# The last stage of a two-block transformer kernel: how expert selection is spread over row steps, when tile 0's queries are turned, and where the closing norms stand

## The edit

The selection is given a target number of steps that follows the count of `u` rows: 1.5 steps per `u` row, 24 `u` rows ahead, at most 3 steps a row, and the 24-step turns of tile 0's part are counted in. Tile 0's four groups of queries are each transposed in the turn after their own product rather than after the next group's, so that part has 8 turns at its end where it had 5. The closing norm of tiles 0 to 2 is cut into pieces that stand 2 to 14 row steps behind the last `v` row; tile 3's pieces stay together. Its sums are kept in PSUM in place of an SBUF buffer. GpSimd waits for a selection once per head (`u`) or once per two heads (`v`), where it waited ahead of every gather.

```diff
                     b = bank(t, PBANKS[p], tl.A, "qt", p, c)
                     mm_tok(t, b, h, 8, w, 512, 0).then_inc(*tl.P.step("qt", p, c))
                     done(w_name("w_pq", p), c, tl.P)
-                    if c:
-                        queries_turned(t, c - 1)
-                        asked.append((p, c - 1))
+                    yield
+                    queries_turned(t, c)
+                    asked.append((p, c))
                     yield
                 else:
                     for f in range(4):
...
                             done(w_name("w_pq", p), c, tl.P)
                             asked.append((p, c))
                         yield
-            if p == 0:
-                queries_turned(t, 3)
-                asked.append((0, 3))
-                yield
-
         def queries_turned(t, c):
             t.wait_ge(*tl.A.at("qt", 0, c))
             b = bank(t, PBANKS[0], tl.A, "q", 0, c)
...
                 if p == 0:
                     a.wait_ge(*tl.P.at("qt", p, c))
                     a.activation(QP0[c], PS[:, held(tl.A, "qt", p, c), :], ACT.Copy).then_inc(*tl.A.step("qt", p, c))
-                    if c:
-                        queries_kept(a, c - 1)
-                        asked.append((p, c - 1))
+                    yield
+                    queries_kept(a, c)
+                    asked.append((p, c))
                     yield
                 else:
                     for f in range(4 * c, 4 * c + 4):
...
                         if f % 4 == 3:
                             asked.append((p, c))
                         yield
-            if p == 0:
-                queries_kept(a, 3)
-                asked.append((0, 3))
-                yield
-
         def queries_kept(a, c):
             a.wait_ge(*tl.P.at("q", 0, c))
             a.activation(QP0[c], PS[:, held(tl.A, "q", 0, c), :], ACT.Copy).then_inc(*tl.A.step("q", 0, c))
...
         WEIGHED = {row_of("pv", 32 * g - 14) if g else row_of("pu", 34): (g // 4, g % 4) for g in range(16)}
         TURNED = {row_of("pv", 32 * g - 8) if g else row_of("pu", 40): (g // 4, g % 4) for g in range(16)}
         SECOND = {row_of("pv", 32 * g + 2): (g // 4, g % 4) for g in range(16)}
+        def after(k):
+            return {row_of("pv", 128 * i + 127) + (k if i < 3 else 0): i for i in range(4)}
+        SUMMED, CENTRED, SQUARED, SCALED, NORMED, SHIFTED = [after(k) for k in (2, 4, 5, 7, 9, 14)]
         COPIED = {row_of("pu", 128 * i): i for i in (1, 2, 3)}
         BATCH, LAST = {}, {}
         for g in range(16):
...
         BESIDE = 30
         HOOK = 10
         SOON = 24
+        LEAD = 24
 
         def in_order(e, part, select, gather=lambda n: None):
 
             asked, ready = [], []
             first, others, chosen = part(e, 0, asked), part(e, 1, asked), select(asked, ready)
-            turns = [0]
-
-            def advance(r):
+            turns, taken = [0], [0]
+
+            def advance(r, pressed=0):
                 turns[0] += 1
-                drain(chosen, 2 if r < LAG else 1)
+                steps = min(max(3 * (LEAD + (r if r < LAG else (r + LAG) // 2)) // 2 - taken[0], pressed), 3)
+                taken[0] += steps
+                drain(chosen, steps)
                 if r >= BESIDE and turns[0] % (8 if (1, 0) in asked else 4) == 0:
                     drain(others, 1)
             for _ in first:
-                drain(chosen, SOON if asked else 0)
+                if asked:
+                    taken[0] += SOON
+                    drain(chosen, SOON)
                 yield
             n = 0
             for r in range(ROWS):
...
                     while PREV[n] < 0 and SPOT[n] >= FEW and (1, 1 + (SPOT[n] - FEW) // 4) not in asked:
                         advance(r)
                     while tab == "pu" and (i, j // 16) not in ready:
-                        advance(r)
+                        advance(r, 1)
                     gather(n)
                     n += 1
                 yield r
...
                     if tab == "pu" and j % BL == BL - 1:
                         a.wait_ge(*pe.V.at("poly", i, j // BL))
                         a.activation(T3, T3, ACT.Sigmoid, scale=2.0 * 0.7978845608028654).then_inc(*pe.A.step("gelu", i, j // BL))
-                    if tab == "pv" and j == 127:
-                        a.wait_ge(*pe.V.at("mean", i))
-                        a.activation(YY, XHR, ACT.Square, bias=STn[:, 1:2], accum_out=STn[:, 2:3]).then_inc(*pe.A.step("sq", i))
+                if r in SQUARED:
+                    i = SQUARED[r]
+                    a.wait_ge(*pe.V.at("mean", i))
+                    a.activation(totals(i), XHR, ACT.Square, bias=STn[:, 1:2], accum_out=STn[:, 2:3]).then_inc(*pe.A.step("sq", i))
                 if r in TURNED:
                     i, c = TURNED[r]
                     a.wait_ge(*pe.V.at("zero"))
...
                     spread_scalar(a, *SECOND[r], 1)
                 yield
         LATE = [MIXf[:, 3072:4096]] + [piece(o_x + 1024 * j) for j in (1, 2, 3)] + [ROW0, GAIN]
-        YY, XHR = MIXf[:, 1024:2048], MIXf[:, 2048:3072]
+        XHR = MIXf[:, 2048:3072]
+
+        def totals(i):
+            b = 4 + 2 * (i % 2)
+            return PS[:, b:b + 2, :].rearrange("p a n -> p (a n)")
         s_late, s_xhr = sem("s_late"), sem("s_xhr")
 
         def rows_gpsimd(g):
...
                 elif SPOT[n] >= FEW:
                     g.wait_ge(*tl.P.at("q", 1, 4 * (1 + (SPOT[n] - FEW) // 4) + 3))
                 if tab == "pu":
-                    g.wait_ge(*pe.V.at("sel", i, j // 16))
+                    if j % 16 == 0:
+                        g.wait_ge(*pe.V.at("sel", i, j // 16))
                     at = EXU[i][:, j:j + 1]
                 else:
-                    g.wait_ge(*pe.V.at("ixv", i, j // 32))
+                    if j % 32 == 0:
+                        g.wait_ge(*pe.V.at("ixv", i, j // 32))
                     o = j // 32 * 32 + j % 4 * 8 + j % 32 // 4
                     at = IXV[i][:, o:o + 1]
                 g.indirect_dma_start(PLACES[SPOT[n]], None, d[tab], bass.IndirectOffsetOnAxis(ap=at, axis=0)
...
                         g.wait_ge(*tl.P.at("mx", 1, 5))
                     g.wait_ge(s_xh[min(i, 2)], 16 if i < 2 else 32)
                     g.dma_start(XHR, XH[i]).then_inc(s_xhr, 16)
-                if f and f[0] == "pv" and f[2] == 127:
-                    g.wait_ge(*pe.V.at("var", f[1]))
-                    to_power(g, STn[:, 3:4]).then_inc(*pe.G.step("rstd", f[1]))
+                if r in NORMED:
+                    i = NORMED[r]
+                    g.wait_ge(*pe.V.at("var", i))
+                    to_power(g, STn[:, 3:4]).then_inc(*pe.G.step("rstd", i))
                 yield
 
         def rows_vector(v):
...
                     v.wait_ge(s_xhr, 16 * (i + 1))
                     pe.V.own(v).tensor_tensor(XHR, XHR, LATE[2], ALU.mult).then_inc(*pe.V.step())
                     pe.V.own(v).tensor_tensor(XHR, XHR, LATE[3], ALU.add).then_inc(*pe.V.step())
-                if f and tab == "pv" and j == 127:
-                    b = 4 + 2 * (i % 2)
+                if r in SUMMED:
+                    i = SUMMED[r]
                     v.wait_ge(*pe.P.at("add", 128 * i + 127))
-                    pe.V.own(v).tensor_tensor(YY, PS[:, b:b + 2, :].rearrange("p a n -> p (a n)"), LATE[0], ALU.mult
-                                              ).then_inc(*pe.V.step("y", i))
-                    pe.V.own(v).tensor_tensor(XHR, XHR, YY, ALU.add).then_inc(*pe.V.step())
+                    pe.V.own(v).tensor_tensor(totals(i), totals(i), LATE[0], ALU.mult).then_inc(*pe.V.step())
+                    pe.V.own(v).tensor_tensor(XHR, XHR, totals(i), ALU.add).then_inc(*pe.V.step("sum", i))
+                if r in CENTRED:
+                    i = CENTRED[r]
                     pe.V.own(v).tensor_reduce(STn[:, 0:1], XHR, AX, ALU.add).then_inc(*pe.V.step())
                     pe.V.own(v).tensor_scalar(STn[:, 1:2], STn[:, 0:1], -1.0 / 1024, None, ALU.mult).then_inc(*pe.V.step("mean", i))
+                if r in SCALED:
+                    i = SCALED[r]
                     v.wait_ge(*pe.A.at("sq", i))
                     v.tensor_scalar(STn[:, 3:4], STn[:, 2:3], 1.0 / 1024, EPS, ALU.mult, ALU.add).then_inc(*pe.V.step("var", i))
+                if r in SHIFTED:
+                    i = SHIFTED[r]
                     v.wait_ge(*pe.G.at("rstd", i))
-                    v.tensor_scalar(XHR, XHR, STn[:, 1:2], STn[:, 3:4], ALU.add, ALU.mult).then_inc(*pe.V.step())
-                    pe.V.own(v).tensor_tensor(XHR, XHR, LATE[4], ALU.mult).then_inc(*pe.V.step())
-                    pe.V.own(v).tensor_tensor(XHR, XHR, LATE[5], ALU.add).then_inc(*pe.V.step("out", i))
+                    v.tensor_scalar(totals(i), XHR, STn[:, 1:2], STn[:, 3:4], ALU.add, ALU.mult).then_inc(*pe.V.step())
+                    pe.V.own(v).tensor_tensor(totals(i), totals(i), LATE[4], ALU.mult).then_inc(*pe.V.step())
```

(13 more changed lines are left out.)

## What the kernel has to compute

```python
def _peer(h, wq, k1, k2, u_tab, v_tab):
    ...
    def block(t):                      # 128 tokens at a time
        q = (t @ wq).reshape(PEER_BLOCK, PEER_HEADS, 2, PEER_DQ // 2)
        s1 = jnp.einsum('thd,nd->thn', q[:, :, 0], k1).astype(jnp.float32)
        s2 = jnp.einsum('thd,nd->thn', q[:, :, 1], k2).astype(jnp.float32)
        v1, i1 = lax.top_k(s1, PEER_TOPK)
        v2, i2 = lax.top_k(s2, PEER_TOPK)
        ...
        score, ci = lax.top_k(cand, PEER_TOPK)
        expert = (...)
        g = jax.nn.softmax(score, axis=-1).astype(t.dtype)
        act = jax.nn.gelu(jnp.einsum('thkd,td->thk', u_tab[expert], t))
        return jnp.einsum('thk,thkd->td', g * act, v_tab[expert]).astype(t.dtype)
...
x = _layer_norm_2(ALPHA * x + xg2 * _peer(...), ln2_g[l], ln2_b[l])
```

## Baseline

| | |
|---|---|
| time, median of 3 runs (lowest to highest) | 3942.25 us (3937.1 to 3945.54) |
| the profiled execution: its own time / span | 3933.12 us / 3931.3 us |
| PE / DVE / ACT / POOL busy, share of the span | 75% / 53% / 18% / 34% |
| gathers of `pu` and `pv` rows, issued by POOL | 512 + 512 |
| first gather of a `u` row, first of a `v` row, last gather | 2371.3, 2515.7, 3900.8 us |
| gather, from issue to landing, median | 12.3 us (`pu`), 13.7 us (`pv`) |
| chain that ended last, by engine | PE 48%, DMA 16%, DVE 13%, issue 7%, POOL 5% |

### Profiler output for the unedited kernel

How to read it: one execution, slowest core, us unless ns; L and a number is a source line. 1 busy time by engine, 2 the same in 40 slices (tenths; PEclk the granted TensorE clock), 3 DMA queues, 4 the chain that set the end, 5 groups by cost and what they waited for, 6 DMA issues and landing times.

```text
span 3931.3 us, 30749 instructions
## 1 busy us (share of the span) xinstructions
PE 2944.3 (75%) x10234; PEld 1414.0 (36%) x10234; DVE 2080.7 (53%) x4335; ACT 714.8 (18%) x1359; POOL 1327.0 (34%) x1337
## 2 busy tenths in 40 slices
PE   8788989999998889987899986487873343333334
PEld 4444544444454454534544554232320010000000
DVE  1675234422004366946615438845577777875542
ACT  2244320000024123642211122100100000000000
POOL 0234300000000003800000102456666777777775
PEclk9859999999999999999999998688986656665567
DMA  3200112334221222221121435789999999999998
GB/s 150 75 1 1 65 64 92 154 129 163 72 86 43 70 85 76 75 91 63 35 107 43 157 117 199 246 309 345 358 361 365 409 409 408 409 409 409 394 409 324
DMA packets 171901, 764.58 MB, mean 194 GB/s; under 512 B 19256, under 2 KB 19256, under 8 KB 160224
## 3 DMA queue, kind: packets, MB, share of 16 engines
q0 software_dynamic: 157904, 580.06, 38.4%
q1 hardware_dynamic: 13824, 182.53, 12.6%
q10 hardware_dynamic: 16, 0.02, 0.0%
HBM read 743.64 MB, written 18.89 MB: 194 GB/s over the span
## 4 chain that ended last, share of the span: by engine, by line
PE 48%; DMA 16%; DVE 13%; issue 7%; POOL 5%; ACT 2%; POOLq 0%; DVEq 0%; ACTq 0%
PE ps L252 16%; DMA arena<-in_pu,arena 13%; PE ps L258 11%; PE ps L1409 6%; PE ps L1479 5%; POOL arena L2925 5%; DVE arena L2963 4%; DMA arena<-in_pv,arena 3%; PE ps L220 2%; PE ps L2853 1%; PE ps L1785 1%; PE ps L1094 1%; PE ps L849 1%; PE ps L1773 1%; PE ps L831 1%
## 5 line engine op out<-in xcount | busy, mean ns | idle before, releaser
L2853 PE MATMUL ps<-arena 128*32 128x512 f32 x2048 | 484.9, 939 | 632.7 <-DMA arena<-in_pv,arena 632.6
L252 PE MATMUL ps<-arena 128*128 128x512 f32 (+1 forms) x1832 | 782.5, 587 | 4.5 <-DMA arena<-in_w_in 1.3
L2925 POOL DMA_INDIRECT arena<-in_pu,arena x512 | 499.5, 976 | 327.7 <-issue 104.3
L2963 DVE CUSTOM_DVE_ANT_0 arena<-arena,ps 128x1024 f32<-128x1024 f32 x378 | 459.7, 1218 | 243.4 <-DMA arena<-in_pu,arena 242.1
L2925 POOL DMA_INDIRECT arena<-in_pv,arena x512 | 504.3, 985 | 206.7 <-issue 96.0
L258 PE MATMUL ps<-arena 128*128 128x512 f32 (+2 forms) x1408 | 536.9, 542 | 2.4 <-DVE arena L1326 0.9
L252 PEld LDWEIGHTS ps<-arena 128*128 128x128 f32 x1832 | 347.0, 191 | 422.7 <-issue 414.2
L2853 PEld LDWEIGHTS ps<-arena 128*32 128x32 f32 x2048 | 94.7, 146 | 951.3 <-issue 939.2
L258 PEld LDWEIGHTS ps<-arena 128*128 128x128 f32 x1408 | 268.7, 192 | 274.5 <-issue 232.6
L220 PE MATMUL ps<-arena 128*128 128x128 f32 x1094 | 204.7, 317 | 201.9 <-DVE arena L2781 89.0
L1479 PE MATMUL ps<-arena 128*128 128x512 f32 x640 | 291.5, 606 | 24.7 <-ACT arena L1864 17.4
(11 more groups left out here) (346 smaller groups left out, 3133.1 us busy)
## 6 DMA issues: line engine op xcount, KB each, us to landing
arena<-in_w_in SPq DMA_DIRECT2D x27, 2048.0 KB, 8.6
arena<-in_w_ada SPq DMA_DIRECT2D x12, 2048.0 KB, 8.2
arena<-in_w_ff_in SPq DMA_DIRECT2D x8, 2048.0 KB, 12.7
arena<-in_w_ff_out SPq DMA_DIRECT2D x8, 2048.0 KB, 12.6
arena<-in_w_pq SPq DMA_DIRECT2D x8, 2048.0 KB, 9.1
aside<-arena POOLq DMA_DIRECT2D x20, 512.0 KB, 4.6
arena<-in_w_at SPq DMA_DIRECT2D x4, 2048.0 KB, 8.6
arena<-in_w_o SPq DMA_DIRECT2D x4, 2048.0 KB, 9.4
```

What stands on the lines that cost most here:

```text
L252: x = t.matmul(PS[:, b, 0:n], hT[:, k, i * 128:(i + 1) * 128], w[:, k, :], start=k == 0, stop=k == nk - 1)
L2853: x = t.matmul(PS[32 * g:32 * g + 32, b + c, :], ZS[m % 32 // 16][:, z:z + 32], row(("pv", i, m % 128))[:, 512 * c:512 * c + 512], start=m ...
L2925: g.indirect_dma_start(PLACES[SPOT[n]], None, d[tab], bass.IndirectOffsetOnAxis(ap=at, axis=0)).then_inc(s_row_in[SPOT[n]], 16)
L2963: v.tensor_tensor_reduce(row(f), row(f), y, 1.0, 0.0, ALU.mult, ALU.add, DOT[i % 2][:, j:j + 1]).then_inc(*pe.V.step("dot", 128 * i + j))
```

## Expected

The prediction took DMA engines at 409 GB/s to bound the gathers from about 3100 us, leaving gains only before it, partly where VectorE bounds. Terms 5 + 3 + 5 + 2 + 1 = 16 us gave 3942 - 16 = 3926 us, range 3906 to 3946.

## Timing with the edit

Run time stayed within half a per cent, up by 0.48%.

| | before | after |
|---|---|---|
| time, median of 10 runs (lowest to highest) | 3941.97 us (3929.11 to 3945.54) | 3961.08 us (3954.46 to 3965.91) |
| ratio to before, 95% interval | | 1.0048 (1.0037 to 1.006) |
| span of the profiled execution | 3931.3 us | 3959.8 us |
| first gather / last gather | 2371.3 / 3900.8 us | 2367.4 / 3929.9 us |

The kernel became 19 us slower, half a per cent. The two profiled executions are 28.5 us apart where the medians are 19 us apart, so a difference between the two traces carries some 9 us of play by their end.

A forecast was written before the change was run, and what follows sets the result against it.

The forecast's parts named there:

- the heads selected by row step 48: Selection before row step 48: seven heads taken where it took eight, so VectorE has 10.5 us less to do.
- The sum: Whole kernel: 5 + 3 + 5 + 2 + 1 = 16 us less, 3942 to 3926 us.
- The first scores 5 us sooner: Start, where VectorE idles 16.4 us: turning group 0's queries without waiting for group 1's product brings scores about 5 us forward.
- Start, 3 us net: Up to row step 48: 10.5 us less selection against seven heads (31 us) before the first dot product; 3 us gained together.
- the fear of an empty queue: Before the first dot product: seven heads of selection in place of four, 31 us in which only nine places can be filled.
- The closing norms, spread over rows: Ends of tiles 0 to 2: spreading returns about 5 us behind tile 0, 2 us behind tiles 1 and 2; tile 3's unchanged.
- Fewer waits on GpSimd: GpSimd's loop of nine places: fewer waits shorten it by perhaps 1 us in total.
- The strongest way to a slower time: Ahead of row 0: seven heads starve the stream 31 us, later work slips, half not caught up, 3957 us; chance of slower 0.13.
- The ceiling of 409 GB/s from 3100 us on: Gather stream from about 3100 us: DMA engines at their ceiling, 1.28 us a gather; the change can't shorten it.

## Review

### Why the prediction was wrong

**The main cause.** The prediction was 3926 us, faster; measured were 3961 us, 19 us slower. The new pacing makes each head's selection one unbroken block of 22 to 25 steps from row step 136 on: a gather that finds its head not ready forces the steps one after another, and with them the pieces of the work of tiles 1 to 3 that are tied to their number. While only nine places (buffers for gathered rows) are in use, until gather 288, such a block stops the stream. Counted by the start of the same gather in both traces, the gathers go from 9 us ahead of the kernel before (gather 128) to 36 us behind it (gather 320), 45 us in all; with the smaller slips since gather 64, where they were 12 us ahead, it is 48 us. With one constant changed, the lead of the target from 24 to 40 rows, so that there is no block up to row step 264, the kernel took 3911.3 us, 50 us less than as changed and 31 us less than before. Of these 50 us, 22 are the work of tiles 1 to 3 that a block pulls together (with that work left at its old rows and the blocks kept, 3938.8 us); the other 27 go with the blocks of selection themselves and what in them waits. What puts the pacing so far behind was read from the code and not run by itself: of the 168 steps offered ahead of row step 0, 23 found no queries and did nothing, but the target counts them as taken.

**The step that failed: selection moved to later rows was entered as a gain, and its later cost was put at nothing.** The prediction compared the heads selected by row step 48, found one fewer, and never asked when that head and the ones behind it would be selected. It didn't follow the loop in which a gather waits for its head: there the target doesn't hold a step back, and every forced step also moves the work of the other tiles. The sum lacked a term of +48 us, larger than all its others. Against these 48 us the start and tile 0's closing norm won some 12 us each.

**The first scores 5 us sooner, by turning the first queries at once.** Right in kind: the first head starts 3.8 us sooner (2357.97 for 2361.79 us), and the first gather too.

**Start, 3 us net for less selection against an emptier queue.** The direction was right and the size too small. By the code, 145 steps are done by row step 48 and not the 168 of seven heads, since 23 were idle: five heads and most of the sixth, where the kernel before has done 192, seven and most of the eighth. That is about two heads less, an estimated 21 us of VectorE at 10.5 us a head, and not one. Gather 8 starts 24.7 us later, as the fear of an empty queue had it, but the rows then run without selection between them: from 2450 to 2550 us the DMA engines move 276 and 340 GB/s for 207 and 290 before, and by gather 64 the kernel is 12 us ahead. First scores and start together were put at 8 us. The two parts don't work apart: with the queries turned at once and the old pacing put back, gather 64 was 12 us late, and the kernel took 3940.0 us in spite of its better norms.

**The closing norms, spread over rows: 5 us for tile 0, 2 us for tiles 1 and 2.** Tile 0's brought 12 us; tile 1's and tile 2's brought some 4 to 5 us each, at gathers 582 and 838, which were given back within about a hundred gathers. With the spread norms as its only edit the kernel before took 3929.3 us, 13 us less. The term was sized by a norm in which nothing is in the way, tile 3's, 9.4 us. Tile 0's waited 11.2 us more, for a power that stood behind gathers in GpSimd's order. The trace of before has that wait, from 2974.3 to 2985.6 us.

**Fewer waits on GpSimd, 1 us.** Not told apart. Back-to-back gathers are issued with 0.30 us between them in both traces, so nothing speaks for a gain.

**The strongest way to a slower time, 3957 us.** Its time was near the measured 3961 by luck, as its mechanism was wrong. It had the seven heads ahead of row 0 starve the stream, and half of that not caught up. All of it is caught up by gather 40 (0.7 us ahead of before), and the kernel with the lead of 40 has the same start and is the fastest. The time was lost 200 us later.

**The ceiling of 409 GB/s from 3100 us on.** This held, and it is why what is lost or won before 3000 us is still there at the end: at gather 328 the changed kernel is 23 us late, at the last 29. The 6 us between them are what is left of small steps both ways, such as 4.6 us lost at gather 494, which waits 4.54 us for a dot product behind a block that the 21 places in use from gather 288 on don't quite cover; a kernel with the lead of 40, which has shorter blocks from row step 288 on, ends 2 us later against before than it stood at gather 328.

How a block spreads over the engines shows in one rule of the Trainium skill, Perfetto Trace Analysis, section "Tensor Engine Instruction (MATMUL, LD_WEIGHTS)", which says that ACT, DVE and GPSIMD are strict FIFO. The trace agrees: the exponential whose input was ready at 2706.1 us (VectorE's last step ends there) ran at 2713.3 us, behind two copies that waited for TensorE and a table load of 1.28 us.

### What to carry to other kernels

Where work is paced by a counter, count what was done and not what was offered, and look at what happens when the counter is wrong: a loop that catches up by force turns an even pace into blocks, and everything tied to its turns comes in blocks too. What is put off has to be priced where it lands: spread over rows, as with the lead of 40, a head of 10 us lost nothing against the kernel before; as one block in front of nine places it cost up to 10 us, and up to 16 with the other work that it pulled together. To compare two long streams of like transfers, lay the k-th start of one beside that of the other; the steps in the difference name the places, and a small operation that one engine does for another in order (the power among the gathers, 11.2 us) is found the same way.

### What the runs showed of the hardware

The pass of the closing norm that shifts and scales (a tensor by scalars, 128x1024 in float32) took 0.81 to 0.87 us when it wrote to SBUF, in the kernel before, and 1.35 us when it wrote to PSUM, in the changed kernel (from SBUF in both); the passes with two tensors took 1.22 to 1.27 us either way. Tile 3's in before:

```profile
3924.93 0.81 DVE L3001 TENSOR_SCALAR arena<-arena 128x1024 f32<-128x1024 f32 x1 [0.68 <-POOL arena L263]
```

The Trainium skill, VectorE: DVE Perf Modes, section "Why PSUM operands drop a tier", says that any PSUM operand leaves float32 at the simple rate; the trace agrees, with the output alone in PSUM. It costs this kernel 0.5 us per tile. A switch of ScalarE's table to the exponential stands at 1.28 us in the trace of the changed kernel (2712.01 us), inside VectorE's wait of 7.52 us.
